# Splitting seven weight loads by partitions and adding fifteen small loads at the end of a two-layer decoder kernel

### What is the reference?

```python
def reference(x, ...):
    for layer in range(2):
        h = rmsnorm(x, norm_mix[layer])
        x = x + (gmlp_retention_mixer(h, ...) if layer == 0 else mla(h, ...))
        h = rmsnorm(x, norm_ffn[layer])
        x = x + peer(h, peer_w_q[layer], peer_sub_keys[layer], peer_u[layer], peer_v[layer])
    return rmsnorm(x, final_norm)

# peer, after 8 heads have each picked 16 experts per token (eb) with gates gb:
act = gelu(einsum('td,thkd->thk', xb, u_tab[eb]))
return einsum('thk,thkd->td', gb * act, v_tab[eb])
```

### Which lines change?

Of the chunks after the first unit, each whose index is a multiple of 10 is loaded by two transfers, partitions 0 to 119 and 120 to 127, both counted by the semaphore of its slot. Behind the last chunk, SyncE waits until the last group of picks but one has its dot products, issues 15 loads of n partitions (n from 1 to 15) by 16 + 6n values from `x` into a part of `work` that nothing reads afterwards, and then stores the output as before; at the end it waits for these loads too.

```diff
+SPARE_EVERY = 10
...
+        tried_landed = sem("tried_landed")
...
-        loads_of = [sum(buffer_of[j] == buffer_of[i] and not is_held(j) for j in range(i + 1)) for i in range(len(chunks))]
+        def parts_of(i):
+
+
+            if chunks[i][1] and i % SPARE_EVERY == 0:
+                return [(0, P - 8), (P - 8, P)]
+            return [(0, P)]
+
+        loads_of = [sum(len(parts_of(j)) for j in range(i + 1) if buffer_of[j] == buffer_of[i] and not is_held(j))
+                    for i in range(len(chunks))]
...
                 if not is_held(i):
-                    sp.dma_start(chunk_tile(i), src).then_inc(w_landed[buffer_of[i]], 16)
+                    for p0, p1 in parts_of(i):
+                        sp.dma_start(chunk_tile(i)[p0:p1], src[p0:p1]).then_inc(w_landed[buffer_of[i]], 16)
...
+
+            sp.wait_ge(dots_set, UNITS * GROUPS - 1)
+            for n in range(1, 16):
+                width, at = 16 + 6 * n, 16 * (n - 1) + 3 * n * (n - 1)
+                sp.dma_start(area(5)[0:n, at:at + width], a["x"][0:n, 0:width]).then_inc(tried_landed, 16)
             for b in range(BLOCKS):
                 sp.wait_ge(final_set, b + 1)
                 sp.dma_start(out[b * P:(b + 1) * P, :], outs[b]).then_inc(out_landed, 16)
+            sp.wait_ge(tried_landed, 16 * 15)
             sp.wait_ge(out_landed, 16 * BLOCKS)
```

### What does the profiler show before the change?

How to read it: one execution, slowest core, us unless ns; L and a number is a source line. 1 busy time by engine, 2 the same in 40 slices (tenths; PEclk the granted TensorE clock), 3 DMA queues, 4 the chain that set the end, 5 groups by cost and what they waited for, 6 DMA issues and landing times. The chain is left out here.

```text
span 1621.5 us, 11724 instructions
## 1 busy us (share of the span) xinstructions
PE 1310.2 (81%) x3236; PEld 591.9 (37%) x3236; DVE 1100.7 (68%) x2629; ACT 377.0 (23%) x978; POOL 613.6 (38%) x528
## 2 busy tenths in 40 slices
PE   8998999687896687888698696889799677777665
PEld 3454444233452243434244242445344222223222
DVE  1116965796676778668647787678658787777665
ACT  0203231211222132232123132323123221212111
POOL 1002332243344444334334444334334555444551
PEclk9999999789898797989899897999899899999888
DMA  9967999999999999999999999999999999999995
GB/s 378 422 264 292 365 421 422 421 421 421 421 420 422 421 421 421 421 419 422 421 421 420 416 415 389 421 401 413 421 422 387 421 422 421 421 422 421 422 411 219
DMA packets 91601, 654.41 MB, mean 404 GB/s; under 512 B 10432, under 2 KB 10576, under 8 KB 13712
## 3 DMA queue, kind: packets, MB, share of 16 engines
q0 software_dynamic: 74400, 538.75, 80.4%
q1 hardware_dynamic: 17136, 114.92, 17.3%
HBM read 652.58 MB, written 1.05 MB: 403 GB/s over the span
## 5 line engine op out<-in xcount | busy, mean ns | idle before, releaser
L814 PE MATMUL moe<-rows,diag 128*128 128x512 f32 x1652 | 850.4, 666 | 276.4 <-ACT diag L1042 276.1
L462 POOL DMA_INDIRECT rows<-in_peer_uv,experts x512 | 606.8, 1185 | 966.6 <-PE moe L814 695.0
L1445 DVE CUSTOM_DVE_ANT_0 rows<-rows,h 128x1024 f32<-128x1024 f32 x512 | 619.1, 1224 | 320.3 <-DMA rows<-in_peer_uv,experts 316.9
L814 PEld LDWEIGHTS moe<-rows,diag 128*128 128x128 f32 x1652 | 336.5, 211 | 761.4 <-issue 374.9
L1035 ACT ACTIVATE gelus<-dots 128x2 f32<-128x2 f32 x256 | 52.1, 204 | 932.3 <-DVE dots L1445 932.1
L505 PE MATMUL ring<-w_ring,work 128*128 128x512 f32 x560 | 254.0, 604 | 12.0 <-DMA w_ring<-in_hy_w_out 5.3
L1042 ACT ACTIVATE diag<-ident,pick_w 128x128 f32<-128x128 f32 x413 | 148.7, 396 | 155.9 <-DVE pick_w L1456 149.4
L505 PEld LDWEIGHTS ring<-w_ring,work 128*128 128x128 f32 x560 | 106.5, 194 | 147.2 <-issue 127.5
L1426 DVE SCALAR_TENSOR_TENSOR x<-rows,pick_w,x 128x1024 f32<-128x1024 f32 x99 | 126.8, 1281 | 0.0
L505 PE MATMUL ring<-rows,work 128*128 128x512 f32 x192 | 86.1, 605 | 2.5 <-DMA rows<-in_hy_w_in 2.5
L1456 DVE TENSOR_TENSOR pick_w<-gelus,gates 128x2 f32<-128x2 f32 x256 | 40.8, 159 | 66.8 <-issue 54.8
(11 more groups left out here) (128 smaller groups left out, 632.4 us busy)
## 6 DMA issues: line engine op xcount, KB each, us to landing
w_ring<-in_hy_w_in SPq DMA_DIRECT2D x25, 1024.0 KB, 11.8
w_ring<-in_peer_w_q SPq DMA_DIRECT2D x22, 1024.0 KB, 10.2
rows<-in_hy_w_in SPq DMA_DIRECT2D x15, 1024.0 KB, 26.0
w_ring<-in_hy_w_out SPq DMA_DIRECT2D x11, 1024.0 KB, 14.1
rows<-in_peer_uv,experts POOLq DMA_INDIRECT x512, 17.5
w_ring<-in_mla_w_out SPq DMA_DIRECT2D x8, 1024.0 KB, 11.7
rows<-in_peer_w_q SPq DMA_DIRECT2D x6, 1024.0 KB, 5.2
w_ring<-in_mla_w_down SPq DMA_DIRECT2D x8, 704.0 KB, 13.2
```

Source lines behind the costliest of these rows:

```text
L462: pool.indirect_dma_start(rows[:, slot, :], None, a["peer_uv"], bass.IndirectOffsetOnAxis(experts[:, u % 2, p:p + 1], 0)).then_inc(rows_la ...
L814: last = nc.tensor.matmul(moe[:, c * BANK:(c + 1) * BANK], diag[:, group % 2, k, :], rows[:, slot, D + c * BANK:D + (c + 1) * BANK], start ...
L1445: last = nc.vector.tensor_tensor_reduce(out=rows[:, slot, 0:D], in0=rows[:, slot, 0:D], in1=h[:], scale=1.0, scalar=0.0, op0=ALU.mult, op1 ...
```

### How fast was the old version?

| what | value |
|---|---|
| median of 3 runs | 1622.18 us (1620.14 to 1622.45) |
| the profiled execution's own time | 1623.2 us |
| its span | 1621.5 us |
| TensorE matmul busy | 1310.2 us (81%) |
| VectorE busy | 1100.7 us (68%) |
| ScalarE busy | 377.0 us (23%) |
| GpSimd busy | 613.6 us (38%) |
| moved by DMA | 654.41 MB, mean 404 GB/s |
| of that the gathers' queue | 538.75 MB, 80.4% of 16 engines' span |
| of that the queue of chunks and stores | 114.92 MB, 17.3% |

### What happened to the run time?

Run time went up by 2.0%.

The changed kernel takes 1654.37 us (median of 5 runs, 1650.16 to 1656.48) against 1622.18 us before (5 runs, 1620.14 to 1622.73). The ratio is 1.0198, with a 95% interval of 1.0187 to 1.0209: about 32 us more, far outside the range of 1619.8 to 1627.5 us.

What follows compares the result with a forecast made beforehand. The prediction took transfers to bound the kernel almost everywhere up to 1605 us. Uneven shares (+1 to +2.2 us) and the moved store (-1.3 us) made about +0.5 us: 1622.7 us, range 1619.8 to 1627.5.

Steps and rivals of the forecast that it cites:

- the range of 1619.8 to 1627.5 us: Whole kernel: predicted range around 1622.7 us; within 0.2% had chance 0.77, faster 0.07, slower 0.16.
- What bounds the kernel: Up to 1605 us: transfers, busy 0.99 and 1.00 at 406 and 414 GB/s; bytes and even engine sharing set time.
- What a split costs: Seven split chunks: one extra 8 KB row on some engines, 0.32 us each, at most 2.2 us, part of it hidden.
- The count of engines that the prediction named (15 and 8): Split chunks: 120 partitions go on 15 engines and 8 on 8, by the Trainium skill; no row showed it.
- The extra issues: Chunks' queue: seven extra issues of 0.33 to 0.43 us each, far apart on that queue.
- The small loads: After 1605.19 us: fifteen issues at about 0.4 us end near 1611.2, hidden before the last store is ready at 1618.44.
- The moved store: First store, 512 KB, moves from 1297.77 to 1611.2 us, into the idle stretch, taking 1.3 us out of the bound stretch.
- The strongest way to a slower kernel: End: odd small loads take 1.2 us or more each, ending at 1623.3 us, stores behind them; with 2.2 us shares, about 1628.
- The chance of 0.16 for slower: Whole kernel: probability given to a time slower by over 0.2%.
- The sums: Whole kernel: +1 to +2.2 us uneven shares, -1.3 us moved store, about +0.5 us; slower case about 1628 us.

### Why was the prediction wrong?

The main cause of the 32 us: while a weight chunk is loaded by a transfer of 120 partitions and one of 8, the packets in flight slow. For 8 KB the median is 507 ns for the chunk and 531 ns for the expert gathers beside it, instead of 313 ns, and 693 ns for the gathers at the 8 partitions. The rate falls from 421 GB/s to between 230 and 273 GB/s for 10 to 16 us at each of the seven split chunks, and 33.6 us of transfer time are lost. The kernel is bound by transfers, so it reaches the end. That cutting by partitions does this is shown; why the packets of the large piece slow is not. With the splits alone, without the small loads, the kernel took 1655.3 us against 1621.62 us.

- **What bounds the kernel: right.** The prediction said that transfers bound it up to 1605 us and that the sharing among the DMA engines sets the time. Lost transfer time came through about one for one: 33.6 us of deficit in the seven stretches of the changed kernel, which took 32 us more, and 32.2 us in those of the kernel with the splits alone, which took 33.7 us more.
- **What a split costs: wrong, and this step carried the miss.** The prediction took one engine's rate, 25 KB/us, as fixed and charged a split with one extra row of 8 KB on some engines, 0.32 us, at most 2.2 us for seven. It never asked whether the rate holds while the split is in flight, and it doesn't. Measured are 33.7 us for seven, 4.8 us each. Uneven shares aren't the main part: the same chunks split at partition 64, with 16 engines and equal shares in both halves, still took 1649.49 us. Two transfers as such aren't it either: split by columns, both with all 128 partitions, the kernel took 1623.46 us. With the 120 partitions loaded and the 8 left out it took 1648.27 us, so the large transfer costs 3.8 us per chunk, and the small one adds 1.0 us. The count of engines that the prediction named (15 and 8) was right; what followed from it was not the cost.
- **Where the rate goes.** Extra loads of 8 rows of 2 KB, 112 of them on 8 engines each, made the kernel 23.6 us slower when each went to 8 neighbouring partitions, and 9.3 us when each went to 8 partitions 4 apart. Neither bytes, sources nor numbers of engines differ. Which partitions the engines write matters, and the gathers beside them pay too (384 ns a packet against 313 ns in one burst, the same way in all 14). The neighbouring ones lay between 64 and 127 and the others between 0 and 63, so the runs don't say which of the two differences counts. That 120 or 64 partitions are slow for the same reason is inferred: the packets slow in the same manner, but the records don't name the engine or the partition of a packet, and for the weight chunks the cut also changes which rows of the source are read together.
- **Why the large piece is slow: open.** By the Trainium skill, SBUF — State Buffer, "Door 1: The DMA port swizzle", the DMA side of SBUF has 16 ports, each for 4 + 4 partitions, and the rate depends on how many of them a transfer reaches: partitions 0 to 63 reach 8 of them, 8 neighbouring ones from 120 on reach 2, and 0, 4, 8 to 28 reach 8. The order of the two kinds of extra loads agrees with it, and so do 261 GB/s instead of 421 at the cut at 64. But by the same list partitions 0 to 119 reach all 16 ports, and their transfer carries 26.7 of the 33.7 us. So the number of ports doesn't account for the largest part.
- **The extra issues: right.** They cost nothing that shows; the split by columns has as many and took 2 us more in all.
- **The small loads: right.** They were forecast to be issued in about 6 us and to hide under the last picks. They took 5.46 us, and the end was 16.34 us long against 16.31 us.
- **The moved store: not resolved.** It was to give back 1.3 us. With the small loads and the later store the kernel took 1654.37 us, without them 1655.3 us; 0.9 us in the forecast direction, but the ratios of the two overlap.
- **The strongest way to a slower kernel, as forecast,** was a slow queue for odd small shapes, at 1628 us. That didn't happen, and the real way wasn't among those considered. The chance of 0.16 for slower was too low because the only price of a 120-partition transfer came from rows of 128-partition ones, which couldn't show a change of rate.
- **The sums.** +1 to +2.2 us for shares less 1.3 us for the store are -0.3 to +0.9 us, so the +0.5 us taken lies above their middle of +0.3. In the slower case, fifteen issues of 1.2 us from 1605.19 end at 1623.2, not 1623.3, and about 1628 us comes out only with the 1.3 us of the store taken off. Neither bears on the miss.

### What carries over to other kernels?

Load tiles that use all 128 partitions by transfers of all 128 partitions, and if a load has to be cut, cut it by columns: seven chunks cut by columns cost 2 us, cut by partitions 28 to 34 us. Such a cut isn't charged alone: it slowed the other transfers in flight too, and each split chunk of 1 MB, whose bytes take 2.5 us at 421 GB/s, cost 4.8 us more. Not every load of fewer partitions does it: beside loads of 8 partitions that lie 4 apart, the gathers' packets stayed at 309 to 314 ns. Look for it in GB/s and in the length of single packets, since the busy share of the DMA engines stayed at 1.0 throughout.

### What did the runs show of the hardware that was not expected?

- Packets slow without any more bytes in flight. The median packet of 8 KB took 313 ns in the kernel before. It took 507 ns (chunk) and 531 ns (gathers) during a load of 120 partitions, 538 and 546 ns during loads of 64 partitions, and 693 ns (gathers) beside one of 8.
- A cut at 64, with equal shares for 16 engines, cost 27.9 us for seven chunks, nearly as much as the cut at 120 (33.7 us).
- SyncE took 5.32 us to issue eight loads of 8 partitions that lie 4 apart, and 2.69 us for eight of neighbouring partitions. Why wasn't looked into.
